# A transformer block on one core: attention and expert choice in one block, odd steps for the norm's tiles, and VectorE dividing the probabilities

## What was changed

Attention and choice are put into one block: where engines met at the end of attention's block, each engine of the choice now waits for the semaphore of the affinities, and VectorE waits for their stores only before it overwrites them. The allocation of the experts' buffers moves into a function `moe_places`, and the semaphores live as long as the joint block. In the last two experts the norm's tiles go from even steps to odd steps, and in the last expert VectorE converts the weights of step Y0 before it sums the rows. In attention the multiplication of the probabilities by the inverse sums leaves GpSimd's orders, and VectorE does it in `invert`, right behind the reciprocal, with one instruction per head.

```diff
@@ -842,10 +842,10 @@
                      words("J0 M0 V0 V1 G0 V2 I0 M1 V3 M2 M3 V4 D0"))
 
 
-        ORDER_POOL = (words("C0 N0 Z0"),
-                      words("N0 T0 C0"),
-                      words("N0 C0 R0"),
-                      words("N0 C0"))
+        ORDER_POOL = (words("C0 Z0"),
+                      words("T0 C0"),
+                      words("C0 R0"),
+                      words("C0"))
 
 
         RING = [(g, w) for g in range(G) for w in ORDER[g] if w[0] in "TXRY"]
...
@@ -947,14 +947,6 @@
                 pool.tensor_tensor(wo_lo[:, :, cols], wo_raw[n], wo_hi[:, :, cols].bitcast(F32),
                                    ALU.subtract).then_inc(wo_lo_done, 1)
 
-            def normalise(i, g):
-                pool.wait_ge(inverted, 4 * i + g + 1)
-                apart(pool, const["carried"])
-                for h in range(HG):
-                    last = pool.tensor_scalar(prob[g][:, h, :], prob[g][:, h, :],
-                                              inv[g][:, h:h + 1], 1.0, ALU.mult, ALU.mult)
-                last.then_inc(normed, 1)
-
             def split_o(i, g):
                 m = 4 * i + g
                 chunk = slice(GK * g, GK * (g + 1))
...
@@ -1000,8 +992,6 @@
                     ni, ng = shift(i, g, -1)
                     ci, cg = shift(i, g, -3)
                     for what, n in ORDER_POOL[g]:
-                        if what == "N" and tile(ni):
-                            normalise(ni, ng)
                         if what == "C" and tile(ci):
                             split_o(ci, cg)
                         if what == "Z" and tile(i - 2):
...
@@ -1173,6 +1163,11 @@
                 dve.wait_ge(expd, HG * (m + 1))
                 wait(dve, normed, m - 3)
                 dve.reciprocal(inv[g][:], total[g][:]).then_inc(inverted, 1)
+                dve.wait_ge(inverted, m + 1)
+                apart(dve, const["carried"])
+                for h in range(HG):
+                    last = dve.tensor_scalar(prob[g][:, h, :], prob[g][:, h, :], inv[g][:, h:h + 1], None, ALU.mult)
+                last.then_inc(normed, 1)
 
             def part(i, g, place, j):
                 m = KB * (4 * i + g) + j
...
@@ -1528,7 +1525,6 @@
         masks_done, missing_done, ranked, chosen_done, slots_done = (sem("masks_done"), sem("missing_done"), sem("ranked"),
                                                                      sem("chosen_done"), sem("slots_done"))
         iotas, tables_done, row_loaded = sem("iotas"), sem("tables_done"), sem("row_loaded")
-        block = ctx.enter_context(nc.Block())
 
         def over_tiles(ap):
             return copies(ap, 1, d.NT)
...
@@ -1544,6 +1540,7 @@
 
         @block.scalar
         def _(act):
+            act.wait_ge(aff_done, d.NT)
             for u in range(stream.RING):
                 stream.convert(act, 0, u, "hi")
             act.wait_ge(iotas, 2)
...
@@ -1610,6 +1609,8 @@
             dve.wait_ge(chosen_done, 2)
             dve.tensor_tensor(chosen[:], early[:], above[:], ALU.add).then_inc(chosen_done, 1)
             dve.wait_ge(ranked, 3)
+
+            dve.wait_ge(aff_stored, 16 * d.NT)
             dve.tensor_tensor(slot_of[:], ps_r[:, 0:NE].rearrange("p (t e) -> p t e", e=d.E), chosen[:],
                               ALU.mult).then_inc(slots_done, 1)
             dve.wait_ge(slots_done, 1)
...
@@ -1625,6 +1626,7 @@
                                      start=(back == 0), stop=(back == d.NT - 1))
                 return last
 
+            pe.wait_ge(aff_done, d.NT)
             for j in range(2):
                 last = pe.transpose(ps_a[:, j * P:(j + 1) * P],
                                     aff[:, j * PER:(j + 1) * PER, :].rearrange("p t e -> p (t e)"), const["ident"][:])
...
@@ -1669,7 +1671,7 @@
     RT = 4
     NN = d.NT + NS
     NEARLY = NN // 2
-    TILE_AT = {6 + 2 * t if t < NEARLY else SUBS + 4 + 2 * (t - NEARLY): t for t in range(NN)}
+    TILE_AT = {7 + 2 * t if t < NEARLY else SUBS + 3 + 2 * (t - NEARLY): t for t in range(NN)}
     assert max(w for w, t in TILE_AT.items() if t < NEARLY) < SUBS and max(TILE_AT) + 3 < 2 * SUBS
 
     with ExitStack() as ctx:
...
@@ -1813,7 +1815,7 @@
                                 store_tile(t - RT + 1)
                             load_tile(t)
                 if not more:
-                    for t in range(NN - RT, NN):
+                    for t in range(NN - RT + 1, NN):
                         store_tile(t)
             run(sp, body)
             for b in range(RT):
...
@@ -2039,20 +2041,20 @@
                         dve.wait_ge(gate_done, e + 1)
                         if more:
                             weigh(e, 0)
-                        else:
-                            dve.wait_ge(used, SUBS * e + Y0)
-                            dve.wait_ge(scattered, 16 * NS * e)
-                            dve.wait_ge(rest_gathered, 16 * NS)
-                            for s in range(NS):
-                                sum_rows(0, s)
-                            for s in range(NS):
-                                dve.wait_ge(rest_added, s + 1)
-                                last = dve.bn_stats(stats[:, 2 + s, 0, :], y[:, s, 0:BANK])
                     if u in TURN_X and more:
                         for f in TURN_X[u]:
                             split_fill(dve, e, f, "lo")
                     if more or u + RING < SUBS:
                         convert(dve, e, u + RING, "lo")
+                    if u == Y0 and not more:
+                        dve.wait_ge(used, SUBS * e + Y0)
+                        dve.wait_ge(scattered, 16 * NS * e)
+                        dve.wait_ge(rest_gathered, 16 * NS)
+                        for s in range(NS):
+                            sum_rows(0, s)
+                        for s in range(NS):
+                            dve.wait_ge(rest_added, s + 1)
+                            last = dve.bn_stats(stats[:, 2 + s, 0, :], y[:, s, 0:BANK])
                     t = tile_at(e, u)
                     if t is not None:
                         take_tile(t)
...
-                                       context)
-            attention(nc, d, io, scratch, const, k_ctx, v_ctx, aff, left_over, begin, block, context)
         with ExitStack() as moe:
-            stream = ExpertWeights(nc, d, io, moe)
-
-            turned_rows = [moe.enter_context(nc.sbuf_tensor(name, [P, n, d.CAP], F32R)) for name, n in
-                           (("xt_hi", d.KD), ("xt_lo", d.KD), ("ht_hi", stream.HF), ("ht_lo", stream.HF))]
-            tables = {"slots": moe.enter_context(nc.sbuf_tensor("slots", [P, d.CAP], F16)),
-                      "slots_i": moe.enter_context(nc.sbuf_tensor("slots_i", [P, d.CAP], I32)),
-                      "token": moe.enter_context(nc.sbuf_tensor("token", [P, d.NT], F16)),
-                      "token_i": moe.enter_context(nc.sbuf_tensor("token_i", [P, d.NT], I32)),
-                      "row_g": moe.enter_context(nc.sbuf_tensor("row_g", [P, d.D], F32)),
-                      "row_b": moe.enter_context(nc.sbuf_tensor("row_b", [P, d.D], F32)),
-                      "minus_half": moe.enter_context(nc.sbuf_tensor("minus_half6", [P, 1], F32)),
-                      "row_g2": moe.enter_context(nc.sbuf_tensor("row_g2", [P, d.D], F32))}
-            choice(nc, d, io, scratch, const, stream, aff, aff, tables)
+            with ExitStack() as stages:
+                block = stages.enter_context(nc.Block())
+                with ExitStack() as context:
+                    k_ctx = context.enter_context(nc.sbuf_tensor("k_ctx", [P, d.G, 2, d.CTX], F32R, align_bytes=256))
+                    v_ctx = context.enter_context(nc.sbuf_tensor("v_ctx", [P, d.NC, d.G, 2 * d.DH], F32R))
+                    begin = Beginnings(nc, d, io, context, stages)
+                    with ExitStack() as weights:
+                        homes = [weights.enter_context(nc.sbuf_tensor(f"first_more{b}", [P, 2 * d.D], F32, align_bytes=256)) for b in range(2)]
+                        wqkv_hi = weights.enter_context(nc.sbuf_tensor("wqkv_hi", [P, d.KD, d.QKV], F32R))
+                        wqkv_lo = weights.enter_context(nc.sbuf_tensor("wqkv_lo", [P, d.KD, d.QKV], F32R))
+                        for table in ("cos", "sin"):
+                            const[table] = weights.enter_context(nc.sbuf_tensor(table, [P, d.NT, d.DH], F32))
+                        left_over = projection(nc, d, io, scratch, const, wqkv_hi, wqkv_lo, k_ctx, v_ctx, homes, begin, block,
+                                               stages)
+                    aff_done, aff_stored = attention(nc, d, io, scratch, const, k_ctx, v_ctx, aff, left_over, begin, block, stages)
+                stream, turned_rows, tables = moe_places(nc, d, io, moe)
+                choice(nc, d, io, scratch, const, stream, aff, aff, tables, aff_done, aff_stored, block, stages)
             experts(nc, d, io, scratch, const, stream, turned_rows, aff, tables, out)
 
 
```

(22 more changed lines are left out.)

## The program it belongs to

```python
p = softmax(concatenate([s_ctx, s_loc, sinks], axis=-1), axis=-1)     # 256 + 384 + 1 logits
o = einsum(p[..., :n_ctx], vc) + einsum(p[..., n_ctx:n_ctx + span], vb)
x = layer_norm(alpha * x + g1 * (o @ w_o), ln1_g, ln1_b)
t = x * (1 + sc2) + sh2
aff = softmax(t @ router, axis=-1)
gate, idx = top_k(aff.T, 256)                                          # each expert's tokens
hid = silu(t[idx] @ w1) * (t[idx] @ w3)
f = scatter_add(idx, (hid @ w2) * gate)
x = layer_norm(alpha * x + g2 * f, ln2_g, ln2_b)
```

## The kernel as it stood

| | before |
|---|---|
| time, median of 3 runs | 3431.76 us (3431.02 to 3431.91) |
| profiled execution: its time, its span | 3431.3 us, 3429.5 us |
| busy over the span: PE, DVE, ACT, POOL | 97%, 60%, 45%, 22% |
| attention, 600 to 800 us: PE, DVE, ACT, POOL busy | 198.72, 146.94, 137.72, 110.14 us |
| last two experts, 3104 to 3384 us (two stretches of 140 us): PE busy | 137.43 and 137.42 us |
| mean granted TensorE clock | 0.984 |

### Profiler output for the unedited kernel

The page is one execution under the profiler, slowest core; times in us unless marked ns, Lnnn a source line. Parts: engine busy times, 40 slices in busy tenths (PEclk is TensorE's granted clock), DMA queues, the critical chain, the costliest instruction groups (busy, mean ns, idle before and its releaser), DMA issues.

```text
span 3429.5 us, 47970 instructions
## 1 busy us (share of the span) xinstructions
PE 3310.2 (97%) x16970; PEld 2699.7 (79%) x16970; DVE 2052.1 (60%) x2416; ACT 1557.0 (45%) x2011; POOL 744.6 (22%) x651
## 2 busy tenths in 40 slices
PE   7999899999999499999999999999999999999997
PEld 4888677777777388888888888888888888888885
DVE  3667677777777555555555555555555555555766
ACT  3333566666666143444434434444344344343442
POOL 0222345555555100000000000000000000000656
PEclk9999999999999699999999999999999999999998
DMA  7455633333333356565565655656656556566783
GB/s 252 158 188 169 221 111 110 108 116 108 115 101 98 129 209 195 195 199 191 201 213 179 216 195 193 205 187 204 207 185 210 195 192 211 181 210 213 251 282 126
DMA packets 345352, 619.60 MB, mean 181 GB/s; under 512 B 18306, under 2 KB 113602, under 8 KB 343234
## 3 DMA queue, kind: packets, MB, share of 16 engines
q1 hardware_dynamic: 333124, 579.64, 49.5%
q0 software_dynamic: 10080, 36.97, 4.6%
q10 hardware_dynamic: 2080, 2.10, 0.2%
HBM read 544.59 MB, written 74.07 MB: 180 GB/s over the span
## 4 chain that ended last, share of the span: by engine, by line
PE 58%; DVE 2%; ACT 1%; issue 1%; POOL 1%; DMA 0%; POOLq 0%; ACTq 0%; DVEq 0%
PE ps_b L2168 29%; PE ps_a L2168 27%; PE ps_et L2092 2%; ACT w_hi L1481 1%; DVE w_lo L1484 1%; DVE hid L2032 1%; POOL rstd L1838 0%; PE ps_i L2082 0%; DVE stats L1975 0%; POOL tile L1844 0%; DMA spare<-res_scr,index_near 0%; POOL tile L1842 0%; POOL spare L1842 0%; DMA xg<-tok_scr,index 0%; POOL spare L1844 0%
## 5 line engine op out<-in xcount | busy, mean ns | idle before, releaser
L1484 DVE TENSOR_TENSOR w_lo<-raw,w_hi 128x2048 fp32r<-128x2048 f32 x384 | 898.6, 2340 | 956.1 <-ACT w_hi L1481 953.3
L1481 ACT ACTIVATE w_hi<-raw 128x2048 fp32r<-128x2048 f32 x384 | 735.8, 1916 | 1259.3 <-PE ps_a L2168 668.6
L1910 POOL DMA_INDIRECT res_scr<-y,index_out x30 | 68.2, 2272 | 1589.8 <-DVE y L1969 1471.6
L2168 PE MATMUL ps_a<-w_hi,xt_hi 128*128 128x512 f32 x1024 | 401.3, 392 | 1.6 <-DVE xt_lo L1771 1.6
L2168 PE MATMUL ps_b<-w_hi,xt_hi 128*128 128x512 f32 x1024 | 402.7, 393 | 0.0
L2168 PE MATMUL ps_a<-w_hi,xt_lo 128*128 128x512 f32 x1024 | 399.5, 390 | 0.0
L2168 PE MATMUL ps_b<-w_hi,xt_lo 128*128 128x512 f32 x1024 | 399.3, 390 | 0.0
L2168 PE MATMUL ps_a<-w_lo,xt_hi 128*128 128x512 f32 x1024 | 399.3, 390 | 0.0
L2168 PE MATMUL ps_b<-w_lo,xt_hi 128*128 128x512 f32 x1024 | 399.2, 390 | 0.0
L1182 DVE TENSOR_TENSOR pt_lo<-ps_pt,pt_hi 128x512 fp32r<-128x512 f32 x320 | 217.7, 685 | 112.6 <-ACT pt_hi L1043 111.4
L1036 ACT ACTIVATE prob<-ps_s,neg_max 128x641 f32<-128x641 f32 x256 | 202.9, 794 | 88.7 <-DVE neg_max L1168 88.3
(11 more groups left out here) (285 smaller groups left out, 6151.5 us busy)
## 6 DMA issues: line engine op xcount, KB each, us to landing
raw<-in_moe_w SPq DMA_DIRECT2D x192, 2048.0 KB, 8.0
k_in<-kt_scr SPq DMA_DIRECT2D x64, 384.0 KB, 4.1
first_ring<-in_ada_w SPq DMA_DIRECT2D x20, 1024.0 KB, 7.4
qt_scr<-first_ring SPq DMA_DIRECT2D x16, 1024.0 KB, 3.8
q_in<-qt_scr SPq DMA_DIRECT2D x64, 256.0 KB, 3.6
v_in<-v_scr SPq DMA_DIRECT2D x64, 192.0 KB, 3.5
kt_scr<-late SPq DMA_DIRECT2D x16, 512.0 KB, 3.7
xa_in<-in_x SPq DMA_DIRECT2D x16, 512.0 KB, 3.7
```

Of the source, the lines that this page charges most:

```text
L1481: eng.activation(self.w_hi[b][:], src, ACT.Copy).then_inc(self.w_hi_done, 1)
L1484: eng.tensor_tensor(self.w_lo[b][:], src, self.w_hi[b][:].bitcast(F32), ALU.subtract).then_inc(self.w_lo_done, 1)
L1910: pool.indirect_dma_start(scratch["res"], bass.IndirectOffsetOnAxis(ap=index_out[s][:], axis=0), y[:, s, :], None, compute_op=ALU.add).the ...
L2168: last = pe.matmul(acc[:, s, :], x[:, k0 + k, rows], w[b][:, k, :], start=(first and k == 0 and i == 0), stop=(stop and k == KH - 1 and i ...
```

## Measured

Change in run time: +5.7%.

The changed kernel takes 3626.7 us (median of 3 runs, 3626.31 to 3629.39) where the kernel before takes 3431.76 us: 1.0573 times as long, 95% interval 1.0559 to 1.0587. The spans of the two profiled executions, 3429.5 and 3624.5 us, differ by 195.0 us, and the border rows divide that: the last affinities of attention end at 1342.44 instead of 1138.43 us, 204.0 us later; from there to the first turn of the choice it is 0.05 instead of 3.81 us, 3.8 us less; from that turn to the end it is 2282.0 instead of 2287.3 us, 5.3 us less.

A forecast was written before the change was run, and what follows sets the result against it. TensorE was taken to set attention's pace, so whatever makes it wait adds time. 3432 + 53 (divisions on VectorE) + 10 (GpSimd's products) - 11 (border, experts, end) = 3484 us; predicted 3482 us, range 3450 to 3522.

The forecast's parts named there:

- The places of the divisions in VectorE's order: Attention: where VectorE does the divisions delays TensorE by 3.3 us per tile, 53 us for 16 tiles.
- GpSimd's division lies a step ahead of its reader, so taking it away frees nothing: Attention: removing the division from GpSimd frees nothing on the path that TensorE sets.
- about 0.5 us: Price of one division on VectorE: 641 elements at half a cycle per element, an estimate.
- 1.9 us for four behind the reciprocal: Price of a group's four divisions on VectorE, standing behind the reciprocal: 1.9 us, an estimate.
- GpSimd's long products ... may hold VectorE up: 10 us more: Attention: GpSimd's long products now fall beside VectorE's divisions and may delay them, 10 us more, an estimate.
- So the 1.9 us arrive whole at TensorE: First of a tile's four groups: the subtraction freeing TensorE's bank stands directly behind the reciprocal, so TensorE waits 1.9 us.
- In the other groups ... 0.5, 0.9 and 0 us: Attention's other three groups: VectorE has idle time behind the reciprocal, leaving estimated costs of 0.5, 0.9 and 0 us.
- shrinks from 3.8 us to near nothing: Border from attention's last affinities to the choice's first turn: 3.8 us nearly vanishes, part of the 11 us gain.
- TensorE's 5.1 us behind `hid` and 2.0 us behind `w_lo` ... mostly go: Last experts: TensorE's waits of 5.1 and 2.0 us mostly disappear, part of the 11 us gain.
- The end gains about 2 us: End of the kernel: about 2 us gained, part of the 11 us gain.
- the 11 forecast: Total gain, 11 us, from the border, TensorE's waits in the last experts, and the end.

## Afterwards

### Why the prediction missed

**The main cause.** The 195 us are the division's move to VectorE, all of them and more: with the division alone given back to GpSimd, the kernel takes 3421.55 us, 0.998 of before. Three things make the loss, and runs that took them away one after the other, in this order, give their sizes, each as a difference of ratios to the kernel before, times 3430 us. Keeping GpSimd's long products (2.4 us each) off the divisions brings 85 us. Moving the divisions behind VectorE's urgent work in its hand-written order brings 28 us in the first group of a tile and 51 us in the other three. 39 us are left, with 2.0 us of waits per tile. Part of this is the slower granted clock after TensorE's waits, of the 85 us above all: from 600 to 1000 us the clock was 0.94 in the changed kernel, 0.99 with the products held off and 1.00 after each of the two moves. TensorE is busy 3361.5 us with the same instructions that took 3310.2 us.

**What failed.** Two terms of the sum (which gives 3484 us, 2 us from the forecast) were far too small. The lockout, in which VectorE's divisions and GpSimd's products stop each other, was put at 10 us and cost 85 us. The places of the divisions in VectorE's order were put at 53 us and cost 118 us: with the lockout taken out the kernel took 3540.13 us, which by itself lies above the upper bound of 3522 us, where the rest of the change without the division takes 3421.55 us.

**"GpSimd's division lies a step ahead of its reader, so taking it away frees nothing": right.** The division is the multiplication of the probabilities by the inverse sums. With it gone, GpSimd's busy time in 200 us of attention fell from 110 to 48 us, and nothing got faster: with the divisions in the best places tried on VectorE the kernel took 3463.37 us, against 3421.55 us with them on GpSimd.

**One division "about 0.5 us", and "1.9 us for four behind the reciprocal": right.** Undisturbed the divisions take 549 ns (median), four in a row 1.94 us. One reading behind it was loose: the neighbour taken as paced by TensorE, 0.66 us for 128x512, is a VectorE subtraction with VectorE's own length. The Trainium skill's page "VectorE: DVE Perf Modes", section "Mode 2×_2P — use both read ports for one tensor", has such an instruction produce two f32 elements per cycle if source and destination are in SBUF and their outermost dimension is even, or odd and equal; the trace agrees, since the same 641 elements take 877 ns in the form that also writes a sum.

**"GpSimd's long products ... may hold VectorE up: 10 us more": the mechanism right, the size wrong by a factor of eight, and this is the larger of the two steps that failed.** In the third of a tile's four groups GpSimd's two residual products and a short subtraction run just when VectorE divides. The engines take turns there: every time GpSimd ends an instruction one division gets in, and the next waits for the next end. The three GpSimd instructions end at 977.85, 980.39 and 982.94 us, and the last three divisions each end 0.35 us behind one of them. Four divisions took 6.59 us instead of 1.94 us, and TensorE stood for 5.57 us. With the products held back until the divisions are done, the same wait was 1.41 us. A row that gives the price of one such meeting stood in the trace of the kernel before: an addition of VectorE with both inputs in SBUF, 0.68 us alone, took 2.86 us where it ran beside a GpSimd product of 2.38 us.

```profile
1120.77 2.38 POOL L996 TENSOR_TENSOR r_and_tt<-r_and_tt,row_rb 128x1024 f32<-128x1024 f32 x1
1120.84 2.86 DVE L1224 SCALAR_TENSOR_TENSOR prob<-xa_in,prob 128x512 f32<-128x512 f32 x1
```

The page "SBUF — State Buffer" of the Trainium skill, section "Who interferes with whom", says that GpSimd and a VectorE instruction in this mode share a port pair, that whoever comes first holds it for the whole instruction, and that tensor_scalar in the form that writes out its accumulator does not take part. The runs agree on the last two points: a division that met a product got in only when the product ended, and with that form no division took over 884 ns beside the same products, and those took 2.36 instead of 2.59 us.

**"So the 1.9 us arrive whole at TensorE", said of the first group of a tile: right in kind, too small.** The wait came, 2.62 us, as the next piece of VectorE's order started 2.67 us behind the start of the reciprocal instead of 0.10 us. With the divisions moved behind other work it was gone, and one of 1.49 us came later in the same group.

**"In the other groups ... 0.5, 0.9 and 0 us": 0.33, then 1.41 (with the lockout taken out), then 1.55 us.** With the first group that is 3.3 us per tile forecast; with the lockout taken out the waits were 6.0 us and a tile took 7.0 us more. What makes up the last 1.0 us stays open. The fourth group was misread. I looked for idle time of VectorE behind the reciprocal, and there is 1.4 us of it, but it stands behind the row maximum that waits there too. ScalarE works in a fixed order: the exponential that needs this maximum stands ahead of a hi part that TensorE needs. So the maximum's delay reached TensorE through ScalarE, as a wait of 1.34 us for that hi part. In the changed kernel the maximum starts at 999.15 us, behind the divisions, the exponential follows it at once, the hi part starts at 1000.78 us, and TensorE goes on at 1001.42 us:

```profile
1000.00 0.80 ACT L1026 ACTIVATE prob<-ps_s,neg_max 128x641 f32<-128x641 f32 x1 [3.68 <-DVE neg_max L1158]
```

With the divisions behind the maximum this wait was gone.

**No term for the clock.** The prediction counted waits only. After a wait of 5.6 us the granted clock was 0.50 for over 4 us of full work. As an estimate from the clock in these stretches it cost 2.4 us per tile, most of the 3.4 us between a tile's loss of 13.5 us and its waits of 10.1 us. In the run with the slower division form (each division also writes a sum and takes 877 ns), which took 3674.91 us, with waits of up to 3.55 us and a clock of 0.89, 5.6 us of a tile's loss were not waits.

**The border between attention and choice "shrinks from 3.8 us to near nothing": right** (3.81 to 0.05 us). **"TensorE's 5.1 us behind `hid` and 2.0 us behind `w_lo` ... mostly go": wrong.** They became 8.0 us behind `hid`. **"The end gains about 2 us": too low**, it is 4.8 us (from the last matmul's start to the end 16.1 instead of 20.9 us, with the division on GpSimd). The two errors partly cancel: with the division on GpSimd 7.3 us came of the 11 forecast.

### What to carry to other kernels

Before work moves to an engine with idle time, look at what runs on GpSimd at that minute: a VectorE instruction of the two-elements form and a GpSimd product exclude each other, and a run of short divisions pays the rest of a long product each time. With orders written by hand, find for each piece of work the next one that another engine needs, through the third engine's order too, and put the new work behind it: that alone was worth 79 us here. Allow for a wait of TensorE to cost more than its length, since the clock can fall behind it: it did behind every wait of 5.6 us in the changed kernel, and behind some waits of 2.3 to 2.7 us.

### What the runs showed of the hardware

Not expected was how the lockout adds up. GpSimd's products ran one right behind the other with gaps under 0.1 us, and VectorE still got exactly one instruction in per gap; neither engine starved, but the side with the short instructions lost 4.6 us and the side with the long ones 0.1 to 0.2 us per product. And how short a wait can cost the clock: in the run with the slower division form TensorE was busy for 1.71 of 4 us, with 2.29 us of it in one wait, and the next 4 us were granted 0.57, while in the kernel whose longest wait per tile was 1.48 us the granted clock from 600 to 1000 us stayed at 1.00. The length of a wait does not decide it alone: in the changed kernel the wait of 2.62 us was followed by 1.00, and of ten such waits between 560 and 1180 us only two were followed by a lower clock. What else decides was not found.
